# High and low halves of the input weights: from GpSimd to ScalarE and VectorE

### Which function is being tuned?

```python
m = silu(c) @ w_ada + b_ada                    # shift1, scale1, gate1, shift2, scale2, gate2
h = rmsnorm(x) * (1 + scale1) + shift1         # (1056, 1024)
z = h @ w_in                                   # w_in: (1024, 7168), float32
lam = exp(sum(lq1 * lk1)) - exp(sum(lq2 * lk2)) + lambda_init
# then: rotary and differential attention, gated MLP, mixing, expert retrieval (second phase)
```

### What was edited?

ScalarE makes the high half by an activation with Copy, VectorE the low half by a subtraction. GpSimd only issues the loads, each once the low half before it is done. The halves of the first two blocks are made ahead of the units; from then on those of block i + 1 are made after the first unit of block i has been taken out of PSUM (ScalarE) or finished (VectorE). On VectorE the conditioning sums (`mod_rows(0)`) come ahead of lambda.

```diff
@@ -232,21 +232,9 @@
                 for n, v in enumerate((g.lambda_q1, g.lambda_k1, g.lambda_q2, g.lambda_k2)):
                     pool.dma_start(lvec[:, n, :], v.broadcast_to([P, DH])).then_inc(s_lv, 16)
 
-                def split(n):
-
-                    nc.gpsimd.tensor_copy(w[0][:, n % 2], w_raw[:]).then_inc(s_high, 1)
-                    pool.wait_ge(s_high, n + 1)
-                    nc.gpsimd.tensor_tensor(w[1][:, n % 2], w_raw[:], w[0][:, n % 2].bitcast(F32), ALU.subtract).then_inc(s_w, 1)
-                    pool.wait_ge(s_w, n + 1)
-                for n in range(NBLK):
-                    if n > 0:
-                        pool.dma_start(w_raw[:], w_view[:, :, n * CB:(n + 1) * CB]).then_inc(s_wl, 16)
-                    pool.wait_ge(s_wl, 16 * (n + 1))
-                    if n == 1:
-                        pool.wait_ge(s_h, 2)
-                    if n >= 2:
-                        pool.wait_ge(s_z, first[n - 1])
-                    split(n)
+                for n in range(1, NBLK):
+                    pool.wait_ge(s_w, n)
+                    pool.dma_start(w_raw[:], w_view[:, :, n * CB:(n + 1) * CB]).then_inc(s_wl, 16)
                     if n == 1:
                         pool.wait_ge(s_mod, 1)
                         load_bias(1)
@@ -366,6 +354,13 @@
                         nc.scalar.activation(zo[0:r, j, :], src, f).then_inc(s_zoa, 1)
                         act.wait_ge(s_zoa, done)
                         act.sem_inc(s_zfree, 1)
+                def w_high(i):
+
+                    act.wait_ge(s_wl, 16 * (i + 1))
+                    if i >= 2:
+                        act.wait_ge(s_z, first[i - 1])
+                    nc.scalar.activation(w[0][:, i % 2], w_raw[:], ACT.Copy).then_inc(s_high, 1)
+                w_high(0)
                 square(0)
                 square(1)
                 act.wait_ge(s_ld, 2)
@@ -385,8 +380,11 @@
                     act.wait_ge(s_hst[b], 16 * len(LATE_GATES) // 2)
                 load_chunk(0)
                 load_chunk(1)
+                w_high(1)
                 for n in range(TILES - 2, len(units)):
                     evacuate(n)
+                    if n in first and 1 <= first.index(n) < NBLK - 1:
+                        w_high(first.index(n) + 1)
                     i = (n - LATER) // PACE + 2
                     if n >= LATER and (n - LATER) % PACE == 0 and i < CHUNKS:
                         load_chunk(i)
@@ -396,14 +394,6 @@
                 dve.wait_ge(s_zero, 1)
                 dve.wait_ge(s_ct, 1)
                 nc.vector.tensor_copy(cT[:, :, 0:NC], ps_t[:, 0:KD * NC].rearrange("p (k c) -> p k c", c=NC)).then_inc(s_ctc, 1)
-                dve.wait_ge(s_lv, 64)
-                for n in range(2):
-                    nc.vector.tensor_tensor_reduce(lprod[:, n, :], lvec[:, 2 * n, :], lvec[:, 2 * n + 1, :], 1.0, 0.0,
-                                                   ALU.mult, ALU.add, ldot[:, n:n + 1]).then_inc(s_ld, 1)
-                dve.wait_ge(s_le, 1)
-                nc.vector.tensor_tensor(ldif, ldot[:, 0:1], ldot[:, 1:2], ALU.subtract).then_inc(s_lam, 1)
-                dve.wait_ge(s_lam, 1)
-                nc.vector.tensor_scalar(g.lam[:], ldif, LAMBDA_INIT, None, ALU.add).then_inc(s_lam, 1)
                 dve.wait_ge(s_zero, 3)
                 dve.wait_ge(s_gl, 64)
 
@@ -420,7 +410,20 @@
                         dve.wait_ge(s_mod, q + 1)
                         nc.vector.scalar_tensor_tensor(out=mod[half, :], in0=mod[half, :], scalar=1.0, in1=gain[half, :],
                                                        op0=ALU.add, op1=ALU.mult).then_inc(s_gain, 1)
+                def w_low(i):
+
+                    dve.wait_ge(s_high, i + 1)
+                    nc.vector.tensor_tensor(w[1][:, i % 2], w_raw[:], w[0][:, i % 2].bitcast(F32), ALU.subtract).then_inc(s_w, 1)
                 mod_rows(0)
+                dve.wait_ge(s_lv, 64)
+                for n in range(2):
+                    nc.vector.tensor_tensor_reduce(lprod[:, n, :], lvec[:, 2 * n, :], lvec[:, 2 * n + 1, :], 1.0, 0.0,
+                                                   ALU.mult, ALU.add, ldot[:, n:n + 1]).then_inc(s_ld, 1)
+                dve.wait_ge(s_le, 1)
+                nc.vector.tensor_tensor(ldif, ldot[:, 0:1], ldot[:, 1:2], ALU.subtract).then_inc(s_lam, 1)
+                dve.wait_ge(s_lam, 1)
+                nc.vector.tensor_scalar(g.lam[:], ldif, LAMBDA_INIT, None, ALU.add).then_inc(s_lam, 1)
+                w_low(0)
                 dve.wait_ge(s_mp, 32)
 
                 def low_hT(t):
@@ -444,6 +447,7 @@
                     if t >= 1:
                         low_hT(t - 1)
                 low_hT(TILES - 1)
+                w_low(1)
                 dve.wait_ge(s_in, NCONST)
                 hd = DH // 2
                 for m in range(2):
@@ -494,6 +498,8 @@
                 for n, (kind, block, t, j, raw, _, before) in enumerate(units):
                     if kind in ("rope", "gate_v"):
                         step(kind, block // 2, t, j, raw, before)
+                    if n in first and 1 <= first.index(n) < NBLK - 1:
+                        w_low(first.index(n) + 1)
                     if n in (LATER + PACE * KD, LATER + 2 * PACE * KD):
                         mod_rows((n - LATER) // (PACE * KD))
 
```

### What did one profiled run look like?

The page is one execution under the profiler, slowest core; times in us unless marked ns, Lnnn a source line. Parts: engine busy times, 40 slices in busy tenths (PEclk is TensorE's granted clock), DMA queues, the critical chain, the costliest instruction groups (busy, mean ns, idle before and its releaser), DMA issues.

```text
span 4385.5 us, 47447 instructions
## 1 busy us (share of the span) xinstructions
PE 2881.3 (66%) x16977; PEld 1800.1 (41%) x16977; DVE 2531.1 (58%) x5648; ACT 581.4 (13%) x1244; POOL 2623.7 (60%) x2513
## 2 busy tenths in 40 slices
PE   5999878688894856758776587756434455333355
PEld 3767546477784524426544354434211123000011
DVE  4568534221789479966744485666467467567411
ACT  2111233111110124411101011001000000000000
POOL 3232623332353677677767677667777677777675
PEclk8999978798997879979987898878667656556656
DMA  6443379997898999999999999999999999999999
GB/s 254 177 155 123 124 266 353 369 359 253 321 374 310 356 389 390 361 394 421 420 410 420 419 417 399 421 420 415 401 373 405 391 419 417 397 419 416 368 417 363
DMA packets 459141, 1565.20 MB, mean 357 GB/s; under 512 B 50487, under 2 KB 99864, under 8 KB 436861
## 3 DMA queue, kind: packets, MB, share of 16 engines
q0 software_dynamic: 351376, 1271.99, 73.4%
q1 hardware_dynamic: 104652, 269.22, 16.0%
q10 hardware_dynamic: 2880, 20.97, 1.3%
HBM read 1514.97 MB, written 47.14 MB: 356 GB/s over the span
## 4 chain that ended last, share of the span: by engine, by line
POOL 30%; DMA 18%; PE 16%; issue 12%; DVE 9%; POOLq 1%; ACT 1%; SPq 0%; DVEq 0%; ACTq 0%
POOL u_rows L1022 13%; POOL v_rows L1035 13%; DMA v_rows<-in_peer_v,expertsT 13%; PE ps_bank L1219 5%; PE ps_y L1389 4%; DVE u_rows L2113 3%; POOL v_rows_extra L1035 3%; DMA u_rows<-in_peer_u,experts 2%; DMA v_rows<-in_cache_v 2%; PE ps_bank L1225 2%; DVE neg_max L1656 1%; PE ps_y L1347 1%; PE ps_bank L1138 1%; DMA v_rows_extra<-in_peer_v,expertsT 0%; POOLq L1055 0%
## 5 line engine op out<-in xcount | busy, mean ns | idle before, releaser
L2113 DVE CUSTOM_DVE_ANT_0 u_rows<-u_rows,h_rows 128x1024 f32<-128x1024 f32 x1056 | 1291.9, 1225 | 1121.2 <-DMA u_rows<-in_peer_u,experts 949.7
L1022 POOL DMA_INDIRECT u_rows<-in_peer_u,experts x1024 | 1079.8, 1054 | 470.8 <-issue 286.1
L1389 PE MATMUL ps_y<-v_rows,w_columns 128*32 128x512 f32 x3552 | 661.7, 881 | 949.3 <-DMA v_rows<-in_peer_v,expertsT 904.2
L1035 POOL DMA_INDIRECT v_rows<-in_peer_v,expertsT x888 | 975.0, 1098 | 478.0 <-issue 250.3
L1389 PEld LDWEIGHTS ps_y<-v_rows,w_columns 128*32 128x32 f32 x3552 | 134.4, 139 | 1330.8 <-issue 1328.6
L1219 PE MATMUL ps_bank<-weights,turned_a 128*128 128x256 f32 (+1 forms) x2688 | 616.7, 390 | 14.6 <-DVE u_then_b L1757 6.3
L1219 PEld LDWEIGHTS ps_bank<-weights,turned_a 128*128 128x128 f32 (+1 forms) x2688 | 510.3, 192 | 155.6 <-issue 77.8
L1225 PE MATMUL ps_bank<-turned_a,weights 128*128 128x256 f32 (+1 forms) x1280 | 272.3, 373 | 0.9 <-ACT turned_a L1413 0.9
L287 PE MATMUL ps_z<-w_in_high,hT_high 128*128 128x512 f32 (+1 forms) x624 | 252.6, 405 | 26.6 <-ACTq L368 12.2
L1389 PE MATMUL ps_y<-v_rows_extra,w_columns 128*32 128x512 f32 x672 | 143.3, 999 | 186.3 <-DMA v_rows_extra<-in_peer_v,expertsT 185.4
L1225 PEld LDWEIGHTS ps_bank<-turned_a,weights 128*128 128x128 f32 x1280 | 233.2, 202 | 62.5 <-issue 36.1
(11 more groups left out here) (288 smaller groups left out, 3691.5 us busy)
## 6 DMA issues: line engine op xcount, KB each, us to landing
u_rows<-in_cache_kT POOLq DMA_DIRECT2D x128, 512.0 KB, 6.7
v_rows<-in_cache_v POOLq DMA_DIRECT2D x128, 512.0 KB, 6.3
weights<-in_w_gates SPq DMA_DIRECT2D x48, 1024.0 KB, 8.4
weights<-in_peer_w_q SPq DMA_DIRECT2D x40, 1024.0 KB, 7.8
w_in_buf<-in_w_in POOLq DMA_DIRECT2D x14, 2048.0 KB, 9.8
weights<-in_w_att_out SPq DMA_DIRECT2D x20, 1024.0 KB, 8.1
weights<-in_w_gm_out SPq DMA_DIRECT2D x20, 1024.0 KB, 7.8
weights<-in_w_out SPq DMA_DIRECT2D x20, 1024.0 KB, 8.0
```

The costliest lines, as they stand in the source:

```text
L1022: pool.indirect_dma_start(ur[:, slot, :], None, g.peer_u, bass.IndirectOffsetOnAxis(ap=col, axis=0)).then_inc(s_ur[slot], 16)
L1035: pool.indirect_dma_start((vx if other else vr)[:, slot, :], None, g.peer_v, bass.IndirectOffsetOnAxis(ap=idxT[:, t % 3, k:k + 1], axis=0) ...
L1389: last = nc.tensor.matmul(ps_y[32 * j:32 * (j + 1), b:b + CB], wcol[:, base:base + 32], (vx if four[j][0] else vr)[:, four[j][1], b:b + CB ...
L2113: nc.vector.tensor_tensor_reduce(ur[:, slot, :], ur[:, slot, :], hrow[:, t % 2, :], 1.0, 0.0, ALU.mult, ALU.add, a[:, s:s + 1]).then_inc(s ...
```

### What were the times without the change?

| | before |
|---|---|
| time, median of 3 runs | 4385.73 us |
| the profiled execution: time, span | 4387.3 us, 4385.5 us |
| mean granted TensorE clock | 0.796 of full speed |
| busy of TensorE, VectorE, ScalarE, GpSimd over the span | 66%, 58%, 13%, 60% |
| TensorE, VectorE, ScalarE, GpSimd busy from 50 to 100 us | 34.60, 33.76, 16.71, 16.34 us |
| the same from 100 to 300 us | 200.00, 117.41, 29.55, 48.43 us |
| the same from 300 to 400 us | 97.98, 84.25, 14.54, 48.16 us |
| the same from 400 to 500 us | 82.07, 78.03, 22.28, 39.09 us |
| granted clock 100 to 400, 400 to 500, 500 to 600 us | 1.00, 0.90, 0.83 |
| last low half in the trace: start, duration | 537.73 us, 8.93 us |
| first GpSimd instruction of the second phase | 569.70 us |

### Faster or slower?

New time over old: 0.9907, so faster.

| | before | after |
|---|---|---|
| time, median | 4383.42 us (4376.77 to 4392.36, 4 runs) | 4340.38 us (4322.10 to 4348.52, 4 runs) |
| span of the profiled execution | 4385.5 us | 4320.4 us |
| second phase begins (GpSimd's first instruction in it) | 569.70 us | 524.62 us |
| GpSimd busy, 300 to 400 us | 48.16 us | 2.65 us |
| granted TensorE clock, 400 to 500 us | 0.90 | 1.00 |

The ratio of the times is 0.9907, 95% interval 0.9884 to 0.9929: 43 us at the medians, 31 to 51 by the interval. The first phase became 45.1 us shorter in the traces. The two profiled executions differ by 65 us; the other 20 lie in the second phase, whose code is the same and which took 3795.8 to 3830.1 us over the six traces of this study (the two with the halves on GpSimd 3815.8 and 3830.1, the four with them on ScalarE and VectorE 3795.8 to 3815.3).

The account below looks back on a forecast made before the run. TensorE was taken to pace the first phase, with its holes as the losses and VectorE's delay by GpSimd as the main cost; 7 + 8 + 19 - 2 = 32 us gave 4,353 us, range 4,338 to 4,370.

Parts of the forecast that it names:

- The main cause: First phase: GpSimd's subtraction holds VectorE, whose addition takes 9.87 us instead of 1.22; ScalarE then releases TensorE's PSUM banks late.
- The 7 us: Start of the kernel: conditioning sums placed ahead of lambda, whose product took 6.11 us, gain about 7 us.
- the 8: TensorE's hole at 64 us: VectorE's addition falls from 9.87 us to 1.22, gaining about 8 us.
- The later waits: TensorE's products in the first phase: of 26.6 us of waits, about 19 go.
- halves that would still come late: Three-tile blocks near the end may still wait, and the second block's weights come later: 2 us lost together.
- What was added: Per block, ScalarE's copy costs 3.8 us and VectorE's subtraction 4.9; VectorE gains more than it gives.
- The way to the slower side: Halves late for most of 13 later blocks, some 5 us each, ending near 4,410 us; slower by over 0.3%: 0.04.

### Why was the prediction right, and where its sizes were off?

**The main cause.** GpSimd's cast and subtraction held up VectorE's instructions with two SBUF inputs, as the forecast had read it, and ScalarE and TensorE waited behind VectorE. With them gone the first phase ended 45.1 us earlier and the time fell by 43 us, ratio 0.9907 (0.9884 to 0.9929); the forecast was 32 us. The measured 4340.38 us lie inside the stated 4,338 to 4,370, close to the edge. Of the 45.1, 24.3 came in the sixth to the eleventh of 14 column blocks of the product z, and these are the part where this cause was tested by itself: idle subtractions on GpSimd, added to the new kernel, took back 21.9 of them, idle fills that only write took 0.9. The whole times were 4360.65 and 4342.89 us, on the same chip. The last link differs: in the old kernel TensorE waited for PSUM banks that ScalarE released late, as its trace shows (a VectorE addition of 0.69 us took 9.20 beside a subtraction, ScalarE waited 16.22 us for VectorE, TensorE 12.2 us for ScalarE); the low half it waited for only in the last three blocks. In the new kernel with idle subtractions it waited 19.2 us for low halves that VectorE made late.

The Trainium skill states the rule behind this hold in "SBUF — State Buffer", section "Who interferes with whom": a VectorE instruction with two SBUF inputs contends with a GpSimd instruction that reads SBUF, not with one that only writes it. The traces agree on both halves: multiplications of 0.69 us took up to 1.75 beside the idle subtractions and 0.69 beside the fills.

**The start: 7 + 8 us forecast, 12.1 came.** The 7 us were for adding the conditioning sums ahead of lambda, the 8 for an addition for the third tile of h that GpSimd had held up. The 7 came and more: the first tile of h began 10.8 us earlier. The addition that had taken 9.87 us took 1.23. But the two do not add up to 19, since the fourth row tile's load, issued behind 9.77 us of rotary-table loads on SyncE, took the addition's place as the wait. The forecast credited its 7 us to the order of VectorE's work alone; the order is only part, and the lambda product of 6.11 us that stood ahead was itself held up by GpSimd (0.23 us after). Put alone into the old kernel the order moved the first tile by 1.6 us and the time by nothing that shows (ratio 1.0008, 0.9991 to 1.0024): GpSimd's subtraction then held the product of the sums with the norm's gain for 6.82 us. With VectorE free, putting lambda first again cost 5.3 us at the first tile and 4.3 at the end of the phase.

**The later waits: 19 less 2 us forecast, 33.0 came (45.1 - 12.1).** TensorE's products had waited 26.6 us in the old kernel, and the forecast took off 19 of them, and gave 2 back for halves that would still come late. This is the term that was mis-sized, by 16 us; the start, 2.9 us under its forecast, hid part of that, so that the first phase gained 13.1 us more than forecast. The direction and the reading (ScalarE late because VectorE is held) were right. Only 1.1 us of the waits were left, so 25.5 went, not 19. The other 7.5 us were not in the line of waits at all: after the three longest holes (6.94, 12.2 and 4.35 us) TensorE's mean granted clock over 10 us was 0.64 to 0.89, between its levels of 1.2 GHz (0.5) and 2.4 GHz (1.0). In the old kernel 26 matmuls took 8.65 us from 480 to 490 us, 0.33 each against 0.22 at the full clock. By this estimate (busy time less 0.222 us for each matmul) the four stretches from 400, 480, 540 and 550 us held 2.0, 2.9, 1.4 and 0.9 us too much, 7.2 together. The two short holes, 0.83 and 2.30 us, were followed by 1.00. In the new kernel the granted clock is 1.00 from 100 to 500 us.

**Within that, the weights' chain.** Of the 33.0 us, 8.7 lie in the last three blocks, of three tiles each, which need no VectorE for their own units. There TensorE had waited 6.7 us for the low half itself. The old chain of load, cast (3.6 us) and subtraction (about 9) gave a block in 23.7 us (first units at 531.30 and 555.03), the new one with 3.62 and 4.42 us in 16.8 (493.14 and 509.94). Idle subtractions on GpSimd left this part at 7.4 us, so it is not the shutting out but the shorter chain. The forecast named no gain for it: its 19 is about the 20.0 us put down to ScalarE's late releases and leaves these 6.7 out. For halves that would still come late it set 2 us; 1.1 came.

**What was added: 3.8 and 4.9 us forecast, 3.62 and 4.42 measured,** on engines that had room: over the whole first phase VectorE was busy 282.28 us, against 336.20 before, although it had taken on 14 subtractions. The way to the slower side, halves late by 5 us for most blocks, did not come: TensorE waited for a low half twice, 1.1 us in all.

**Not settled:** the second phase, with the same code, took 3795.8 to 3830.1 us over six traces, so a change of the first phase by 4 to 8 us can't be read from these times. Nor can it be excluded that the change gains something there too: with lambda first again the time was 57.9 us below that of the old kernel on the same chip, while the first phase was 40.8 us shorter. That the 43 us measured lie so near the 45.1 of the first phase may be chance. How much of the hold was the cast's and how much the subtraction's was not tested.

### What carries over to other kernels?

When an engine's instruction has several durations, look which instruction of another engine runs beside the long ones, and whether both read SBUF; the cost of GpSimd's work may be on VectorE's line, and then a third engine's. Price a long hole in TensorE's work by the hole and by the lower clock that may follow it, stretch by stretch, not by the line of waits alone. When a wait at the start is removed, look for the next wait that it hid before adding up gains.

### What was not expected?

- The idle subtractions slowed both sides: eight of them took GpSimd 12.68 us where VectorE was at its rotary steps, and 10.91 us where VectorE stood idle (from 512.29 us). VectorE's instructions of 0.69 us took 1.66 to 1.75 there, so each engine let the other in between instructions.
- ScalarE and VectorE together made the halves in 8.0 us (3.62 + 4.42), GpSimd in about 12.8 (3.67 + 9.18).
- A VectorE instruction with 32 partitions was held like one with 128: a multiplication of 32 x 512 took 8.17 us under GpSimd's subtraction at 300 us in the old kernel, and 0.68 without one.
